# Retention scores in three split passes, a later place for every other head's scores, and reordered first and last steps, in a one-core decoder trunk

## The chip, the core and the metric

The kernel runs as one program on one core of a Trainium2 chip. The metric is the device time in microseconds of one launch. Before the change three runs gave 1014.38, 1014.53 and 1014.58 us; the median is 1014.53. The profile is of a further execution.

## What is computed

The reference is a two-layer decoder trunk over 256 tokens of width 1024, in float32, batch 1. Each layer adds half a SwiGLU block, a mixer and half a SwiGLU block to the residual stream x. The mixer of the first layer is retention, that of the second sliding-window attention over one shared K and V. Cut to what the change touches:

```python
q, k, v, g = split(h @ w_in)                  # 4 heads, q and k 256 wide, v and g 512 wide
q = rotate(q); k = rotate(k) * 256 ** -0.5    # pairs turned by an angle per token
# in chunks of 128 tokens; together with the state it is, per head:
scores = q @ k.T * decay                      # decay[n, m] = gamma ** (n - m) for n >= m, else 0
out = scores @ v
out = out * rsqrt(mean(out * out) + eps) * silu(g)
x = x + out @ w_out
```

The kernel computes the whole 256 by 256 causal block of scores at once, without a state. SwiGLU is `(silu(h @ w_gate) * (h @ w_up)) @ w_out` with an inner width of 2816, of 22 blocks of 128.

## The kernel before

**Layout and products.** x is kept transposed, as eight tiles of 128 features by 256 tokens. Matmuls with weights keep float32 accuracy by splitting: each operand is a high part in float32r and a remainder, low = value - high, also in float32r. One 128 by 128 block of weights costs two matmuls: its high part against the 512 columns [high | low] of the activations, and its low part against the 256 high columns (`weight_block`). `whole_block` does the same in three matmuls of 256 columns that add up in one half of the bank, so that no two halves have to be added afterwards. `token_block` has the tokens in the rows of the result and takes three matmuls of 512 columns.

**Weights.** They come in units of up to 128 by 2048, in one sequence for the whole program, into four slots. SyncE loads unit u once the low part of unit u - 4 exists. ScalarE makes the high part (`split` in its block, L343) and waits for TensorE to be done with unit u - 4; VectorE makes the remainder (`split`, L663). Each engine's order of work is written out by hand, and each engine executes its list strictly in that order.

**Retention.** A head c has six units: queries, keys, half of the gate, two units of values, and the other half of the gate. TensorE goes through them in this order (`ret_head`, L1443), with the scores behind the first value unit, and ends with the values times the scores (float32r in three passes for the first 128 keys, plain float32 for the other 128). Queries, keys and gate halves use banks 0 to 3 in pairs. Each pair of banks is emptied in two steps: ScalarE copies the low halves into tmp (`lo_half`, L474), VectorE adds the high halves (`add_halves`, L929) and raises pair_free. TensorE waits for pair_free before it writes the pair again, and the next head's queries wait for the last `add_halves` of this head. The values wait for the masked scores and for v_lo, the remainder of v (L974).

VectorE's list for head c, other than the first: add_halves(0), rotate the queries (L935 to L939), split of the second value unit, add_halves(1), rotate the keys, norm_y of head c - 1 (eleven small operations for the norm, from L997, then two over 1024 columns, L1001 and L1007), split of the second gate unit, store_y (L1013), add_halves(2) and its scaling, two splits for the next head, mask and split of the scores (L968 to L971), v_lo, a split, add_halves(3) and its scaling (L944), a split. ScalarE's list: lo_half(0), split, lo_half(1), split, lo_half(2), split, store_y, split, two copies of the values, gate, split, lo_half(3), split, gate, and the squares of the head's output (L504), into y_sq. POOL sums these squares (from L1213 to L1198) and TensorE sums them over the partitions in the next head's key unit.

**The first steps.** ScalarE splits the first two units in quarters (L626), unit 2 in two halves (L631), then squares x in four operations (L634); VectorE makes the remainders (L1147, L1156), then the sum of the squares in three additions (`first_sums`, L1130 to L1132), then unit 3's remainder.

**The last steps.** The last tile of the last output projection, tile 7, goes through `whole_block` for all 22 blocks into bank 5, and VectorE adds it to x in one operation (`last_tile`, L846). The tile before it uses bank 4.

Of the kernel before, what the change touches and what calls it, by code (L numbers as in the profile page):

```python
# [20 lines left out]
F32 = mybir.dt.float32  # L21
F32R = mybir.dt.float32r
# [6 lines left out]
P = 128  # L29
T = 256  # L30
# [28 lines left out]

WARM_UP = 10  # L60
SLOTS = 4
UNIT = 2048
# [61 lines left out]
def trunk(nc, x_t, gains, w_in, w_out, w_ret, w_ret_out, w_kv, w_q, w_o, rot, decay, rope, head_gains,  # L124
# [14 lines left out]
    q_rot = at("q_rot", [P, 2, T], F32, big + 32768)  # L139
    k_rot = at("k_rot", [P, 2, T], F32, big + 34816)  # L140
    v_hi = at("v_hi", [P, DV], F32R, big + 36864)
    v_nat = at("v_nat", [P, DV], F32, big + 38912)
# [29 lines left out]
    y_f = at("y_f", [P, 4, T], F32, misc)  # L172
    y_sq = at("y_sq", [P, 4, T], F32, misc + 4096)
    rope_raw = at("rope_raw", [P, 2, 2, HD], F32, misc)
    gain_raw = at("gain_raw", [P, 2, 2, HD], F32, misc + 1024)
# [48 lines left out]
    tile_done, out_lo_half, x_done = sem("tile_done"), sem("out_lo_half"), sem("x_done")  # L224
    pair_lo_half, pair_free = sem("pair_lo_half"), sem("pair_free")
    rot_ready, v_copied, v_split = sem("rot_ready"), sem("v_copied"), sem("v_split")
    score_done, masked, pv_done = sem("score_done"), sem("masked"), sem("pv_done")
# [14 lines left out]
    dve_chain, pool_chain, act_chain = sem("dve_chain"), sem("pool_chain"), sem("act_chain")  # L242
    stored = sem("stored")

# [29 lines left out]
    with nc.Block() as block:  # L274
# [57 lines left out]
        def _(act):  # L332
# [129 lines left out]
            def ret_head(c):  # L462
# [13 lines left out]
                def silu(j):  # L476
# [4 lines left out]
                    nc.scalar.activation(gate[:, 2 * (j - 2):2 * (j - 2) + 2, :], t, ACT.Silu).then_inc(g_silu, 1)  # L481

                lo_half(0)
                split(u + 4)
                lo_half(1)
                split(u + 5)
                lo_half(2)
                split(u + 6)
# [83 lines left out]
            def attention():  # L572
# [40 lines left out]
                for d in range(DT):  # L613
                    h_hi_tile(ATT + 1, d)
                    if d in (4, 7):
                        split(v + {4: 2, 7: 3}[d])

            act.dma_start(gain[:], gains).then_inc(gains_loaded, 16)
            act.dma_start(x[:, 1, :], x_t[1, :, :]).then_inc(x_loaded[1], 16)
            act.wait_ge(ones_ready, 1)  # L620
            nc.scalar.activation(col_t[:, 0:1], ones[:, 0:1], ACT.Copy)
            for d in range(DT):
                s, cols = quarter(d)
                h_hi_tile(0, d)
                act.wait_ge(first_landed[d] if d % 4 < 3 else landed[s], 16)
                nc.scalar.activation(w_hi[:, s, cols], stage[:, s, cols], ACT.Copy).then_inc(  # L626
                    first_hi if d % 4 < 3 else hi_ready, 1)
            for q in range(2):
                act.wait_ge(landed[2] if q else half_landed, 16)
                cols = slice(q * UNIT // 2, (q + 1) * UNIT // 2)  # L630
                nc.scalar.activation(w_hi[:, 2, cols], stage[:, 2, cols], ACT.Copy).then_inc(  # L631
                    hi_ready if q else half_hi, 1)
            for k in range(4):
                nc.scalar.activation(x_sq[:, 2 * k:2 * k + 2, :], x[:, 2 * k:2 * k + 2, :],  # L634
                                     ACT.Square).then_inc(x_squared, 1)
            split(3)
# [16 lines left out]
        def _(dve):  # L653
# [189 lines left out]
            def last_tile():  # L843

                dve.wait_ge(used, UNITS)
                nc.vector.scalar_tensor_tensor(x[:, 7, :], ps[:, 5, 0:T], 0.5, x[:, 7, :], ALU.mult,  # L846
                                               ALU.add).then_inc(x_done, 1)

# [71 lines left out]
            def ret_head(c):  # L920
# [11 lines left out]
                def rotate(j, dst, cs):  # L932
# [58 lines left out]

            def norm_y(c):

# [5 lines left out]
                dve.wait_ge(sum_read, n)  # L999
                rsqrt(n_v[:], n_t[:], r_head[:])  # L1000
                chain.step(nc.vector.tensor_tensor(y_f[:].rearrange("p (b a) n -> p b a n", b=2),  # L1001
                                                   ps[:, 5:7, :].rearrange("p b (a n) -> p b a n", a=2),
# [23 lines left out]
            def retention():  # L1026
                for c in range(HEADS_R):
                    ret_head(c)
                last_head_sum()
                norm_y(HEADS_R - 1)  # L1030
                store_y(HEADS_R - 1)
# [51 lines left out]
            def attention():  # L1083
# [56 lines left out]
            for d in range(DT):  # L1140
# [85 lines left out]
        def _(pe):  # L1226
# [123 lines left out]
            def ffn(f):  # L1350
# [19 lines left out]
                if f == 3:  # L1370
                    out_tile(f, 0, pairs)
                    out_tile(f, 1, pairs, whole_block)

# [14 lines left out]

            def out_tile(f, d, i, block=weight_block):

# [3 lines left out]
                for part in range(2):  # L1394
                    u = u0 + 2 * d + part
                    pe.wait_ge(lo_ready, u + 1 + 4 * i)
                    for b in range(FT // 2):
                        k = FT // 2 * part + b
                        if d == 0 and k in (0, 10, 18, 20):

                            pe.wait_ge(a_ready, CREDIT + GROUPS * f + {0: 5, 10: 9, 18: 10, 20: 11}[k])
                        last = block(4 + d, u % SLOTS, b, act_t[:, k, :], k == 0, k == FT - 1)
                    last.then_inc(used, 1)
# [39 lines left out]
            def ret_head(hh, i):  # L1443
# [11 lines left out]
                for part in range(2):  # L1455
# [347 lines left out]
```

## Time and profile before

| | |
|---|---|
| median of three runs | 1014.53 us |
| the profiled execution | 1015.04 us, of which the span from first to last instruction is 1013.2 |
| TensorE matmuls busy | 1008.8 us (100% of the span) |
| VectorE busy | 791.3 us (78%) |
| ScalarE busy | 497.2 us (49%) |
| POOL busy | 101.4 us (10%) |
| granted TensorE clock, mean | 1.000 of 2.4 GHz |
| HBM traffic | 182 GB/s over the span |

How to read it: PE is TensorE's matmuls, PEld its weight loads, DVE is VectorE, ACT ScalarE, POOL GpSimd and SP SyncE; SPq and PEq are the sequencers. L1228 is the helper through which nearly all matmuls go, so they are told apart by their operands. A float32 matmul appears as two records. Matmul ends are modelled, and neighbouring records overlap; the distance between starts is what a matmul costs in a stream. In a timeline, equal instructions next to each other are merged into one line with a count, and the bracket gives the engine's idle time before the line and what ended it. A line without a bracket followed its predecessor with hardly a pause.

### The profile page before, as it was taken

How to read it: one execution, taken by the hardware profiler on the slowest of the kernel's cores; microseconds unless marked ns; L12 is line 12 of the kernel's file. 1: busy time of each engine (PE TensorE's matmuls, PEld its weight loads, DVE VectorE, ACT ScalarE, POOL GpSimd, SP SyncE). 2: the span in 40 equal slices, each digit the busy share in tenths (PEclk: the TensorE clock that was granted, in tenths of full speed). 3: DMA queues.
4: the chain of work that ended last, by engine and by line, in shares of the span. 5: the costliest groups of instructions: out<-in, count | busy, mean ns of one | idle time of the engine just before them, and what ended most of it. 6: DMA issues, size and time to landing. Idle time of an engine off the chain costs nothing.

```text
span 1013.2 us, 15870 instructions
## 1 busy us (share of the span) xinstructions
PE 1008.8 (100%) x5932; PEld 886.0 (87%) x5932; DVE 791.3 (78%) x898; ACT 497.2 (49%) x541; POOL 101.4 (10%) x103
## 2 busy tenths in 40 slices
PE   9999999999999999999999999999999999999998
PEld 8888888888888888888888888888897898888888
DVE  6987866797897878777777787787778977977743
ACT  7455434544443354454444454464447945544432
POOL 0000013201101052000013100001220041000000
PEclk9999999999999999999999999999999999999999
DMA  8665456653553544555455645535562345544461
GB/s 338 253 225 189 136 175 211 246 195 117 215 186 111 194 169 180 214 184 184 149 176 199 246 166 207 188 133 172 187 247 111 112 161 186 208 168 167 160 190 63
DMA packets 32295, 185.31 MB, mean 183 GB/s; under 512 B 3840, under 2 KB 6400, under 8 KB 16128
## 3 DMA queue, kind: packets, MB, share of 16 engines
q1 hardware_dynamic: 31968, 184.64, 51.0%
q8 instruction: 23, 0.38, 0.1%
q10 hardware_dynamic: 288, 0.16, 0.1%
q14 instruction: 16, 0.13, 0.0%
HBM read 183.73 MB, written 1.05 MB: 182 GB/s over the span
## 4 chain that ended last, share of the span: by engine, by line
PE 97%; DMA 1%; SPq 1%; DVE 0%; ACT 0%; issue 0%; DVEq 0%
PE ps L1228 97%; DMA stage<-w_in_dram 1%; PE ps L1599 1%; SPq L297 0%; SPq L295 0%; DVE w_lo L663 0%; ACT x_sq L634 0%; PE ps L1566 0%; DVE x_sq L1130 0%; ACT w_hi L631 0%; DVE x_sq L1131 0%; PE ps L1558 0%; SPq L304 0%; SPq L300 0%; DVE sq_sum L1132 0%
## 5 line engine op out<-in xcount | busy, mean ns | idle before, releaser
L1228 PE MATMUL ps<-h,w_hi 128*128 128x512 f32 x1664 | 556.3, 393 | 0.3 <-DVE w_lo L663 0.2
L1228 PE MATMUL ps<-h,w_lo 128*128 128x256 f32 x1664 | 430.4, 279 | 0.0
L663 DVE TENSOR_TENSOR w_lo<-stage,w_hi 128x2048 fp32r<-128x2048 f32 (+1 forms) x190 | 398.8, 2108 | 25.3 <-ACT w_hi L343 25.0
L1228 PEld LDWEIGHTS ps<-h,w_hi 128*128 128x128 f32 x1664 | 309.9, 188 | 67.7 <-DVE w_lo L663 0.4
L343 ACT ACTIVATE w_hi<-stage 128x2048 fp32r<-128x2048 f32 (+1 forms) x190 | 326.7, 1728 | 4.9 <-PE ps L1228 4.7
L1228 PEld LDWEIGHTS ps<-h,w_lo 128*128 128x128 f32 x1664 | 301.8, 189 | 3.5
L1228 PE MATMUL ps<-act_t,w_hi 128*128 128x512 f32 (+1 forms) x726 | 240.0, 386 | 0.0
L1228 PE MATMUL ps<-act_t,w_lo 128*128 128x256 f32 x704 | 189.9, 279 | 0.0
L1228 PEld LDWEIGHTS ps<-act_t,w_hi 128*128 128x128 f32 x726 | 134.4, 188 | 28.4
L375 ACT ACTIVATE tmp<-ps 128x1024 f32<-128x1024 f32 x44 | 45.1, 1026 | 189.7 <-PE ps L1228 189.7
L1228 PEld LDWEIGHTS ps<-act_t,w_lo 128*128 128x128 f32 x704 | 130.3, 189 | 0.3
L745 DVE TENSOR_TENSOR tmp<-ps,tmp 128x1024 f32<-128x1024 f32 x44 | 53.8, 1223 | 68.2 <-ACT tmp L375 68.2
L408 ACT ACTIVATE tmp<-ps 128x256 f32<-128x256 f32 x39 | 14.8, 380 | 118.7 <-PE ps L1228 118.7
L1228 PE MATMUL ps<-w_hi,h 128*128 128x512 f32 x192 | 60.3, 395 | 0.0
L791 DVE SCALAR_TENSOR_TENSOR tmp<-ps,tmp 128x256 f32<-128x256 f32 x39 | 16.4, 422 | 54.0 <-ACT tmp L408 54.0
L380 ACT ACTIVATE tmp<-tmp 128x512 f32<-128x512 f32 x44 | 27.9, 633 | 62.2 <-DVE tmp L751 62.2
L751 DVE TENSOR_TENSOR tmp<-tmp,r_row 128x1024 f32<-128x1024 f32 x44 | 53.9, 1226 | 1.5
L1175 POOL TENSOR_TENSOR sq_sum<-x 128x256 f32<-128x256 f32 x5 | 3.1, 614 | 478.6 <-DVE x L793 415.5
L1228 PE MATMUL ps<-y_t,w_hi 128*128 128x512 f32 x128 | 43.3, 392 | 0.0
L1184 POOL TENSOR_TENSOR sq_sum<-sq_sum,sq 128x256 f32<-128x256 f32 x31 | 42.9, 1383 | 2.4
L1181 POOL TENSOR_TENSOR sq<-x 128x256 f32 x31 | 31.2, 1007 | 113.7 <-DVE x L793 112.1
L1228 PEld LDWEIGHTS ps<-w_hi,h 128*128 128x128 f32 x192 | 35.1, 188 | 7.8 <-issue 0.7
(182 smaller groups left out, 766.6 us busy)
## 6 DMA issues: line engine op xcount, KB each, us to landing
stage<-w_in_dram SPq DMA_DIRECT2D x85, 1024.0 KB, 4.8
stage<-w_out_dram SPq DMA_DIRECT2D x64, 704.0 KB, 4.1
stage<-w_ret_dram SPq DMA_DIRECT2D x24, 1024.0 KB, 4.8
stage<-w_ret_out_dram SPq DMA_DIRECT2D x8, 1024.0 KB, 4.8
stage<-w_q_dram SPq DMA_DIRECT2D x4, 1024.0 KB, 5.6
stage<-w_o_dram SPq DMA_DIRECT2D x4, 1024.0 KB, 4.8
stage<-w_in_dram SPq DMA_DIRECT2D x8, 256.0 KB, 5.0
stage<-w_in_dram SPq DMA_DIRECT2D x2, 512.0 KB, 6.8
```

The source lines that it names most:

```text
L343: nc.scalar.activation(w_hi[:, s, 0:n], stage[:, s, 0:n], ACT.Copy).then_inc(hi_ready, 1)
L375: nc.scalar.activation(t, ps[:, 4 * (g % 2):4 * (g % 2) + 4, T:2 * T], ACT.Copy).then_inc(in_lo_half, 1)
L380: nc.scalar.activation(tmp[:, g % 2, 0:512], tmp[:, g % 2, 0:512], ACT.Silu).then_inc(in_silu, 1)
L408: nc.scalar.activation(tmp[:, d % 2, 0:T], ps[:, bank, T:2 * T], ACT.Copy, scale=scale).then_inc(out_lo_half, 1)
L663: nc.vector.tensor_tensor(w_lo[:, s, 0:n], stage[:, s, 0:n], w_hi[:, s, 0:n].bitcast(F32), ALU.subtract).then_inc(lo_ready, 1)
L745: nc.vector.tensor_tensor(t, ps[:, 4 * (g % 2):4 * (g % 2) + 4, 0:T], t, ALU.add).then_inc(in_free, 1)
L751: nc.vector.tensor_tensor(t, t, same(r_row[:], 4), ALU.mult).then_inc(in_scaled, 1)
L791: chain.step(nc.vector.scalar_tensor_tensor(t, ps[:, bank, 0:T], scale, t, ALU.mult, ALU.add))
L1181: nc.gpsimd.tensor_tensor(sq[:].rearrange("p (a n) -> p a n", a=1), x[:, ds(i + 1, 1), :], x[:, ds(i + 1, 1), :], ALU.mult).then_inc(sq_do ...
L1184: nc.gpsimd.tensor_tensor(sq_sum[:], sq_sum[:], sq[:], ALU.add).then_inc(sum_added, 1)
L1228: return nc.tensor.matmul(out_, w, x_, start=start, stop=stop)
L1599: last = nc.tensor.transpose(ps[:, P_T_BANKS[e][r], q * P:(q + 1) * P], s[:, h0 + head, kb * P:(kb + 1) * P], ident[:])
```

## The change

There are three parts.

1. *First steps.* Two of the four squares of x move ahead of ScalarE's work on unit 2, and the addition of these two pairs moves ahead of VectorE's work on unit 2.
2. *Last steps.* Tile 7 takes `weight_block` for 18 blocks, into both halves of bank 5, and `whole_block` for the last four, into bank 4. VectorE adds the two halves of bank 5 to x while the four blocks run, and bank 4 at the end.
3. *Scores of retention.* The product of the first 128 keys with all 256 queries is made in float32r in three passes, high by high, high by low and low by high. ScalarE makes the high parts q_hi and k_hi and keeps a float32 copy of the later 128 queries, q_late; VectorE makes the low parts, in place of q_rot and of the first half of k_rot. The product of the later 128 keys with q_late stays float32. q_hi, k_hi and q_late lie where y_sq lies, so they wait for POOL's sum of the head before. The norm of head c - 1 (`head_norm`) is cut off `norm_y` and stands ahead of `keys_lo`. Heads 0 and 2 (hh = 0) have their scores behind the second value unit, heads 1 and 3 behind the first as before. In head 0 VectorE's split of the second value unit moves ahead of the rotation of the keys.

```diff
@@ ScalarE, ret_head(c) @@
+                def queries_hi():
+                    act.wait_ge(rot_ready, 2 * c + 1)
+                    act.wait_ge(sum_added, added_for(RET) + c)
+                    nc.scalar.activation(q_late[:], q_rot[:, :, P:T], ACT.Copy)
+                    nc.scalar.activation(q_hi[:], q_rot[:], ACT.Copy).then_inc(rot_hi_ready, 1)
+                def keys_hi():
+                    act.wait_ge(rot_ready, 2 * c + 2)
+                    nc.scalar.activation(k_hi[:], k_rot[:, :, 0:P], ACT.Copy).then_inc(rot_hi_ready, 1)
                 lo_half(0)
                 split(u + 4)
                 lo_half(1)
+                if c:
+                    queries_hi()
                 split(u + 5)
-                lo_half(2)
+                if c:
+                    keys_hi()
+                    lo_half(2)
+                else:
+                    queries_hi()
+                    lo_half(2)
+                    keys_hi()
                 split(u + 6)
@@ ScalarE, start @@
+            for k in range(2):
+                x_squares(k)
             for q in range(2):
...
-            for k in range(4):
-                nc.scalar.activation(x_sq[:, 2 * k:2 * k + 2, :], x[:, 2 * k:2 * k + 2, :],
-                                     ACT.Square).then_inc(x_squared, 1)
+            for k in range(2, 4):
+                x_squares(k)
             split(3)
@@ VectorE, last_tile @@
+                dve.wait_ge(paired_done, 1)
+                for part in halves(5):
+                    chain.step(add_part(part))
                 dve.wait_ge(used, UNITS)
-                nc.vector.scalar_tensor_tensor(x[:, 7, :], ps[:, 5, 0:T], 0.5, x[:, 7, :], ALU.mult,
-                                               ALU.add).then_inc(x_done, 1)
+                add_part(ps[:, 4, 0:T]).then_inc(x_done, 1)
@@ VectorE, ret_head(c) @@
+                def queries_lo():
+                    dve.wait_ge(rot_hi_ready, 2 * c + 1)
+                    nc.vector.tensor_tensor(q_lo[:], q_rot[:], q_hi[:].bitcast(F32), ALU.subtract).then_inc(rot_lo_ready, 1)
+                def keys_lo():
+                    dve.wait_ge(rot_hi_ready, 2 * c + 2)
+                    nc.vector.tensor_tensor(k_lo, k_rot[:, :, 0:P], k_hi[:].bitcast(F32),
+                                            ALU.subtract).then_inc(rot_lo_ready, 1)
...
                 if c:
                     rotate(0, q_rot, q_cs)
                     split(u + 4)
+                    queries_lo()
                     add_halves(1)
                     rotate(1, k_rot, ret_cs)
+                    head_norm(c - 1)
+                    keys_lo()
                     norm_y(c - 1)
...
                     add_halves(1)
                     rotate(0, q_rot, q_cs)
+                    split(u + 4)
                     rotate(1, k_rot, ret_cs)
-                    split(u + 4)
+                    queries_lo()
+                    keys_lo()
                     split(u + 5)
@@ VectorE, start @@
+            def half_sums(k):
+                dve.wait_ge(x_squared, 2 * k + 2)
+                chain.step(nc.vector.tensor_tensor(x_sq[:, 4 * k:4 * k + 2, :], x_sq[:, 4 * k:4 * k + 2, :],
+                                                   x_sq[:, 4 * k + 2:4 * k + 4, :], ALU.add))
             def first_sums():
-                dve.wait_ge(x_squared, 4)
-                half = x_sq[:, 0:4, :]
-                chain.step(nc.vector.tensor_tensor(half, half, x_sq[:, 4:8, :], ALU.add))
-                chain.step(nc.vector.tensor_tensor(x_sq[:, 0:2, :], x_sq[:, 0:2, :], x_sq[:, 2:4, :], ALU.add))
+                half_sums(1)
+                chain.step(nc.vector.tensor_tensor(x_sq[:, 0:2, :], x_sq[:, 0:2, :], x_sq[:, 4:6, :], ALU.add))
...
+            half_sums(0)
             for q in range(2):
@@ TensorE, last_tile (in place of out_tile(f, 1, pairs, whole_block)) @@
+                for k in range(FT):
+                    u, b = u0 + k // (FT // 2), k % (FT // 2)
+                    if b == 0:
+                        pe.wait_ge(lo_ready, u + 1)
+                    if k < PAIRED:
+                        last = weight_block(5, u % SLOTS, b, act_t[:, k, :], k == 0, k == PAIRED - 1)
+                    else:
+                        if k == PAIRED:
+                            last.then_inc(paired_done, 1)
+                            pe.wait_ge(x_done, DT * FFN_NORM[3] + 9)
+                        last = whole_block(4, u % SLOTS, b, act_t[:, k, :], k == PAIRED, k == FT - 1)
@@ TensorE, ret_head(hh, i) @@
-                    if part == 0:
-                        pe.wait_ge(rot_ready, 2 * c + 2)
-                        for kb in range(2):
-                            for e in range(2):
-                                last = matmul(ps[:, 4, T * kb:T + P * kb], k_rot[:, e, kb * P:(kb + 1) * P],
-                                              q_rot[:, e, kb * P:T], e == 0, e == 1)
+                    if part == 1 - hh:
+                        pe.wait_ge(rot_lo_ready, 2 * c + 2)
+                        for e in range(2):
+                            matmul(ps[:, 4, 0:T], k_hi[:, e, :], q_hi[:, e, :], e == 0, False)
+                            matmul(ps[:, 4, 0:T], k_hi[:, e, :], q_lo[:, e, :], False, False)
+                            matmul(ps[:, 4, 0:T], k_lo[:, e, :], q_hi[:, e, :], False, e == 1)
+                        for e in range(2):
+                            last = matmul(ps[:, 4, T:T + P], k_rot[:, e, P:T], q_late[:, e, :], e == 0, e == 1)
                         last.then_inc(score_done, 1)
```

## Rows read from the trace of the kernel before

**Rows 1.** The page, its parts 1 (busy time) and 4 (chain).

```profile
PE 1008.8 (100%) x5932; PEld 886.0 (87%) x5932; DVE 791.3 (78%) x898; ACT 497.2 (49%) x541; POOL 101.4 (10%) x103
...
PE 97%; DMA 1%; SPq 1%; DVE 0%; ACT 0%; issue 0%; DVEq 0%
```

**Rows 2.** Waits of TensorE: in total, times, longest.

```profile
PE ps L1228 <- DVE w_lo L663: 0.2, 1, 0.2
```

**Rows 3.** Timeline of the start: start, us, line, operation, [idle before, what ended it].

```profile
14.31 1.06 ACT L631 ACTIVATE w_hi<-stage 128x1024 fp32r<-128x1024 f32 x1 [1.05 <-DMA stage<-w_in_dram]
...
16.55 2.18 ACT L634 ACTIVATE x_sq<-x 128x512 f32<-128x512 f32 x4
...
18.76 1.23 DVE L1130 TENSOR_TENSOR x_sq<-x_sq 128x1024 f32<-128x1024 f32 x1 [0.85 <-ACT x_sq L634]
...
23.50 1.21 PE L1228 MATMUL ps<-h,w_hi 128*128 128x512 f32 x4 [0.23 <-DVE w_lo L663]
```

**Rows 4.** Timeline of the end.

```profile
1000.83 0.39 PE L1228 MATMUL ps<-act_t,w_hi 128*128 128x512 f32 x1
...
1002.22 0.40 PE L1228 MATMUL ps<-act_t,w_hi 128*128 128x256 f32 x2
...
1009.76 0.40 PE L1228 MATMUL ps<-act_t,w_hi 128*128 128x256 f32 x2
...
1010.32 0.42 DVE L846 SCALAR_TENSOR_TENSOR x<-ps,x 128x256 f32<-128x256 f32 x1 [6.60 <-PE ps L1228]
```

**Rows 5.** Timeline of TensorE, retention head 1, from the scores to the next head.

```profile
250.00 1.47 PE L1228 MATMUL ps<-q_rot,k_rot 128*128 128x256 f32 x8
251.22 0.71 PE L1228 MATMUL ps<-w_hi,h 128*128 128x512 f32 x2
...
262.34 0.28 PE L1228 MATMUL ps<-s_hi,v_hi 128*128 128x256 f32 x1
...
263.78 1.06 PE L1228 MATMUL ps<-s_mask,v_nat 128*128 128x128 f32 x8
264.59 1.17 PE L1228 MATMUL ps<-h,w_hi 128*128 128x512 f32 x4
```

**Rows 6.** Timeline of ScalarE, head 1, the second low half.

```profile
239.17 0.60 ACT L474 ACTIVATE tmp<-ps 128x512 f32<-128x512 f32 x1 [3.41 <-PE ps L1228]
```

**Rows 7.** Timeline of POOL, end of the sum over head 0.

```profile
232.65 0.74 POOL L1198 TENSOR_TENSOR sq_parts<-sq_all,sq_parts 128x256 fp32r<-128x256 f32 x1
```

**Rows 8.** Timeline of VectorE, head 1.

```profile
233.98 0.69 DVE L929 TENSOR_TENSOR tmp<-ps,tmp 128x512 f32<-128x512 f32 x1 [3.83 <-ACT tmp L474]
...
236.90 2.29 DVE L663 TENSOR_TENSOR w_lo<-stage,w_hi 128x2048 fp32r<-128x2048 f32 x1
239.80 0.69 DVE L929 TENSOR_TENSOR tmp<-ps,tmp 128x512 f32<-128x512 f32 x1 [0.60 <-ACT tmp L474]
240.53 0.69 DVE L935 TENSOR_TENSOR rot_a<-tmp,ret_cs 128x512 f32<-128x512 f32 x1
241.14 0.42 DVE L936 TENSOR_TENSOR rot_b<-tmp,ret_cs 128x256 f32<-128x256 f32 x1
241.47 0.42 DVE L937 TENSOR_TENSOR rot_b<-tmp,ret_cs 128x256 f32<-128x256 f32 x1
...
260.56 0.68 DVE L974 TENSOR_TENSOR v_lo<-ps,v_hi 128x512 fp32r<-128x512 f32 x1
261.16 2.28 DVE L663 TENSOR_TENSOR w_lo<-stage,w_hi 128x2048 fp32r<-128x2048 f32 x1
263.36 0.68 DVE L929 TENSOR_TENSOR tmp<-ps,tmp 128x512 f32<-128x512 f32 x1
```

**Rows 9.** Timeline of VectorE, head 0: key rotation and last addition.

```profile
209.25 0.69 DVE L935 TENSOR_TENSOR rot_a<-tmp,ret_cs 128x512 f32<-128x512 f32 x1
...
226.06 0.69 DVE L929 TENSOR_TENSOR tmp<-ps,tmp 128x512 f32<-128x512 f32 x1 [0.27 <-ACT tmp L474]
```

**Rows 10.** Timeline of TensorE, first matmuls of head 1.

```profile
227.48 1.86 PE L1228 MATMUL ps<-h,w_hi 128*128 128x512 f32 x7
```

More of the change, by code:

```diff
@@ L60 @@
 WARM_UP = 10
+PAIRED = FT - 4
 SLOTS = 4
@@ L140, in trunk @@
     k_rot = at("k_rot", [P, 2, T], F32, big + 34816)
+    q_lo = at("q_lo", [P, 2, T], F32R, big + 32768)
+    k_lo = at("k_lo", [P, 2, T], F32R, big + 34816)[:, :, 0:P]
     v_hi = at("v_hi", [P, DV], F32R, big + 36864)
@@ L173, in trunk @@
     y_sq = at("y_sq", [P, 4, T], F32, misc + 4096)
+    q_hi = at("q_hi", [P, 2, T], F32R, misc + 4096)
+    k_hi = at("k_hi", [P, 2, P], F32R, misc + 6144)
+    q_late = at("q_late", [P, 2, P], F32, misc + 7168)
     rope_raw = at("rope_raw", [P, 2, 2, HD], F32, misc)
@@ L225, in trunk @@
     pair_lo_half, pair_free = sem("pair_lo_half"), sem("pair_free")
+    rot_hi_ready, rot_lo_ready = sem("rot_hi_ready"), sem("rot_lo_ready")
     rot_ready, v_copied, v_split = sem("rot_ready"), sem("v_copied"), sem("v_split")
@@ L242, in trunk @@
     dve_chain, pool_chain, act_chain = sem("dve_chain"), sem("pool_chain"), sem("act_chain")
-    stored = sem("stored")
+    paired_done, stored = sem("paired_done"), sem("stored")
     def halves(banks):
@@ L616, in attention, with x_squares @@
                         split(v + {4: 2, 7: 3}[d])
+            def x_squares(k):
+                nc.scalar.activation(x_sq[:, 2 * k:2 * k + 2, :], x[:, 2 * k:2 * k + 2, :],
+                                     ACT.Square).then_inc(x_squared, 1)
             act.dma_start(gain[:], gains).then_inc(gains_loaded, 16)
@@ L843, in last_tile, with add_part @@
             def last_tile():
+                def add_part(part):
+                    return nc.vector.scalar_tensor_tensor(x[:, 7, :], part, 0.5, x[:, 7, :], ALU.mult, ALU.add)
+                dve.wait_ge(paired_done, 1)
+                for part in halves(5):
+                    chain.step(add_part(part))
                 dve.wait_ge(used, UNITS)
-                nc.vector.scalar_tensor_tensor(x[:, 7, :], ps[:, 5, 0:T], 0.5, x[:, 7, :], ALU.mult,
-                                               ALU.add).then_inc(x_done, 1)
+                add_part(ps[:, 4, 0:T]).then_inc(x_done, 1)
             def rope_(src, a, b, n, which, t):
@@ L990, in last_head_sum, with head_norm @@
                                         ALU.subtract).then_inc(sum_added, 1)
-            def norm_y(c):
+            def head_norm(c):
                 n = sums_before(RET) + 1 + c + 1
@@ L1000, in norm_y @@
                 rsqrt(n_v[:], n_t[:], r_head[:])
+            def norm_y(c):
                 chain.step(nc.vector.tensor_tensor(y_f[:].rearrange("p (b a) n -> p b a n", b=2),
@@ L1029, in retention @@
                 last_head_sum()
+                head_norm(HEADS_R - 1)
                 norm_y(HEADS_R - 1)
@@ L1371, in ffn @@
                     out_tile(f, 0, pairs)
-                    out_tile(f, 1, pairs, whole_block)
+                    last_tile()
             def out_tile_in_passes(f, d, i):
@@ L1387, in out_tile_in_passes, with last_tile, out_tile @@
                     last.then_inc(used, 1)
-            def out_tile(f, d, i, block=weight_block):
+            def last_tile():
+                u0 = FIRST["out", 3] + 14
+                pe.wait_ge(x_done, DT * FFN_NORM[3] + 8)
+                for k in range(FT):
[9 more added lines that the diff above has]
+                        last = whole_block(4, u % SLOTS, b, act_t[:, k, :], k == PAIRED, k == FT - 1)
+                    if b == FT // 2 - 1:
+                        last.then_inc(used, 1)
+            def out_tile(f, d, i):
                 m, u0 = FFN_NORM[f], FIRST["out", f]
@@ L1401, in out_tile @@
                             pe.wait_ge(a_ready, CREDIT + GROUPS * f + {0: 5, 10: 9, 18: 10, 20: 11}[k])
-                        last = block(4 + d, u % SLOTS, b, act_t[:, k, :], k == 0, k == FT - 1)
+                        last = weight_block(4 + d, u % SLOTS, b, act_t[:, k, :], k == 0, k == FT - 1)
                     last.then_inc(used, 1)
```

## The prediction, made before the changed kernel was run

> **What bounds the kernel now.** I read the page first: TensorE is busy for the whole span, and 97% of the chain that ended last is its matmuls [rows 1]. A stage where another engine ends last would show as a wait of TensorE, so its waits came next: beyond the wait for the constants at the very start there is one, of 0.2 us [rows 2]. So the time is the sum of TensorE's matmuls, and every other engine's work is hidden under them. That reading has a trap: hidden does not say by how much. In the retention heads, where the change adds work to VectorE and ScalarE, I therefore laid the timelines of the engines side by side and looked for the slack: when VectorE releases TensorE, against when TensorE gets there.
>
> The trace is of an execution of 1015.04 us (span 1013.2). The median of the runs is 1014.53, 0.51 below; I sum against 1015.04 and take 0.51 off at the end. A measurement of this kernel can tell about 0.2%, 2 us, from no change.
>
> **Start.** ScalarE waits 1.05 us for unit 2's first half and squares x only behind its second half. The half sum on VectorE therefore starts at 18.76, unit 3's remainder behind it, and TensorE waits for that until 23.50, 0.23 us by its idle column [rows 3]. Two squares take 1.1 us (four take 2.18), the length of ScalarE's gap, and their half sum fits the gap of VectorE that ends with the remainder of unit 2. The other half sum then comes at about 17.9, behind squares that end at 17.7, and unit 3's remainder about 1 us sooner, more than the wait is long. **-0.23 us**, and no more, because behind that wait TensorE has none for the rest of this stage.
>
> **End.** The last 22 blocks go in three matmuls of 256 columns: the first starts at 1002.22, the last at 1009.76, so 0.359 us each. The four blocks ahead of them, in one matmul of 512 and one of 256, take (1002.22 - 1000.83)/4 = 0.348 [rows 4]. Eighteen change form: 18 x 0.011 = **-0.20 us**. The two new additions into x cost 0.42 us each, as the one at 1010.32 does, and run under the four blocks left (1.44 us); without that cover they would put 0.9 on the end. The new wait for tile 6's addition, whose bank the four blocks take, has eighteen blocks of time to be met.
>
> **Scores.** They hold TensorE from 250.00 to 251.22, 1.22 us [rows 5]. The four float32 matmuls of 128 columns behind the values (eight records) take 264.59 - 263.78 = 0.81, 0.20 each. Two of that kind stay, 0.41, so the two of 256 columns cost 0.81. In their place come six float32r matmuls of 256 columns at (263.78 - 262.34)/12 = 0.12: 0.72. That saves 0.09 per head, 0.4 in all, if nothing else ends later. Setting the scores of heads 0 and 2 behind the second value unit has no price of its own: VectorE's masking, which reads them, is itself late (below).
>
> **The split, on ScalarE and VectorE, in head 1.** ScalarE starts the second low half at 239.17 [rows 6]; four squares of that width in 2.18 us, the last 0.63 long, make 0.52 from start to start, so its next instruction starts at about 239.68. There the change puts q_late and q_hi, ahead of all else on ScalarE. POOL's sum, which they wait for too, ends at 233.4 [rows 7], no hindrance. For q_late, half as wide, I take 0.30 (bounds 0.26, half of the price of 512, and 0.52, all of it); it lies nearer to the half, since most of an operation's time goes with its width. q_hi takes 0.63. It ends at 240.6.
>
> VectorE is free sooner. Its weight split starts at 236.90 and takes 2.20 (261.16 to 263.36), to 239.1; before, it then added the halves at 239.80, as soon as the low half was there [rows 8]. Now queries_lo stands ahead of that addition and cannot start before 240.63. It takes 0.61 (512 wide, with a successor that needs nothing of it: 240.53 to 241.14), so the addition starts at 241.24, 1.44 late. keys_lo takes 0.33 more (256 wide: 241.14 to 241.47). Its operand k_hi is made by ScalarE under the head norm, a chain of eleven operations that now stands ahead of keys_lo, so there is no wait. **1.77 late** from there.
>
> From 240.53 on to the scaling behind 263.36 VectorE's timeline of this head has no idle time, so nothing makes the 1.77 good. Late next are the masks, the value remainder v_lo (it ends at 260.56 + 0.68 + 1.77 = 263.0) and the head's last addition (263.36 + 0.68 + 1.77 = 265.8). TensorE waits for both: it needs v_lo at 262.34 less the 0.09 saved, and the last addition, which frees banks 0 and 1 for the next head's queries, at 264.59 less 0.09 [rows 5]. So there are two new waits: 0.8 us ahead of the values, and 0.55 behind them. The next head starts at 265.84 for 264.59: **+1.25 us**, the saving included. Of the 1.77 about 0.5 was slack; the rest is TensorE's.
>
> Each head's VectorE work begins with an addition that comes from TensorE's query unit, 3.8 us idle before it in head 1 [rows 8]. So lateness doesn't pile up from head to head, and it isn't made good inside one either. Heads 2 and 3 repeat the pattern instruction for instruction; behind head 3 the output projection waits for the same last addition. **3 x 1.25 = +3.75.** Head 2's scores, moved or not, are done before its mask starts.
>
> **Head 0** is different. There the change puts a weight split ahead of the key rotation (at 209.25 before [rows 9]). It covers the wait for q_hi, and queries_lo covers k_hi, so only 0.61 + 0.33 = 0.94 is added. The head's last addition waited 0.27 for ScalarE; back to back it would have begun at 225.8, now at 226.7, and ends at 227.4. TensorE started the next head at 227.48 [rows 10] and would come 0.09 sooner. Even: **-0.06**.
>
> Sum: -0.23 - 0.20 - 0.06 + 3.75 = +3.26. 1015.04 + 3.26 = 1018.3, less 0.51: **1017.8**.
>
> With q_late and the successions at their lower bounds a head loses 1.15; with q_late at 0.52 and both subtractions at the price of an operation that is waited for (0.73, from 239.80 to 240.53, and 0.46 for 256) it loses 1.7. So this case's own range is 1017.4 to 1019.2.
>
> **Rivals.**
> 1. *All hidden (not slower).* VectorE's additions stay within the slack and only TensorE's own work counts: -0.23 - 0.20 - 0.4 = -0.8, 1013.7. It decides at 0.5 us per head, from the end of the last addition (264.04) to 264.59. For it: VectorE is busy for 78% of the span, and TensorE shows no wait in these heads. Against it: 24 us of VectorE without a gap. Chance 0.14.
> 2. *q_hi is early.* If VectorE did not wait for ScalarE, only 0.94 is added and 0.45 lost per head: 1.35 - 0.49 = +0.9, 1015.4. Against it: q_hi follows the second low half on ScalarE, which can't start before TensorE ends the key unit. Chance 0.08.
> 3. *Every added VectorE operation costs its full length and a gap*, 0.73 and 0.46 in place of 0.61 and 0.33: 0.25 more per head, 1018.6. The trace has both prices [rows 8]: 0.73 behind 239.80, where the next operation waits for the result, and 0.61 behind 240.53, where it doesn't. The Trainium skill's page "VectorE: DVE Perf Modes", section "The DRAIN you can't avoid", says that the next operation does not start until the pipeline is empty, and that leaving out semaphores doesn't change it; by it the dear price would hold in both places, and the 0.61 of the rows speaks against it. Chance 0.08.
> 4. *Heads 1 and 3 wait at the scores.* rot_lo is there at 249.4 + 0.1, TensorE at 250.0; a lateness beyond 0.5 shows as a wait there, but takes as much from the two waits behind it. The time stays: part of the forecast.
>
> **How the numbers follow.** The forecast has 0.70. The range, 1015.2 to 1019.3, takes in rivals 2 and 3 and leaves out rival 1. Slower by over 0.2% (above 1016.6): 0.70 + 0.08, less 0.02 for values between rival 2 and the forecast, 0.76. Within 0.2%: rivals 1 and 2 mostly, 0.20. Faster: 0.04, since all savings together don't reach 2 us.
>
> **What would show it.** Right: TensorE's waits list VectorE's v_lo and its addition of halves, three of each, some 0.8 and 0.5 us; VectorE idles some 1.5 us ahead of queries_lo in heads 1 to 3; the scores take 1.13; the wait at the start is gone; the last 22 blocks take 7.7 us. Wrong: no TensorE wait in the heads, queries_lo starting where the weight split ends, or heads 37.0 us apart where I expect 38.4.

## The result, and the profile after

The changed kernel takes **1018.18 us** (median of 7 runs, 1017.65 to 1018.33) where the kernel before took 1014.53 beside it: a ratio of 1.0036, 95% interval 1.0027 to 1.0046, so 3.65 us slower. 1017.8 was predicted, in a range of 1015.2 to 1019.3. The profiled execution took 1018.14 us, with a span of 1016.2.

The page of the changed kernel, its parts 1 and 4, answers to [rows 1]:

```profile
PE 1008.9 (99%) x5922; PEld 885.1 (87%) x5922; DVE 795.7 (78%) x909; ACT 502.8 (49%) x553; POOL 100.5 (10%) x103
...
PE 92%; DVE 6%; issue 1%; ACT 0%; ACTq 0%; DVEq 0%
```

TensorE is as busy as before. Its share of the chain fell from 97% to 92%, and VectorE's rose from 0% to 6%. The waits of TensorE (in total, times, longest) say where:

```profile
PE ps L1292 <- DVE v_lo L1029: 2.8, 3, 0.9
...
PE ps L1292 <- DVE tmp L968: 0.2, 1, 0.2
```

VectorE's own waits, from 225 to 345 us:

```profile
DVE q_lo L985 <- ACT q_hi L495: 4.3, 3, 1.4
```

Three waits for v_lo, one in each of heads 1 to 3, and in each of the same heads VectorE waits 1.4 us for ScalarE's q_hi. The timeline of VectorE in head 1 answers to [rows 8]:

```profile
236.03 2.29 DVE L696 TENSOR_TENSOR w_lo<-stage,w_hi 128x2048 fp32r<-128x2048 f32 x1
239.75 0.69 DVE L985 TENSOR_TENSOR q_lo<-q_rot,q_hi 128x512 fp32r<-128x512 f32 x1 [1.44 <-ACT q_hi L495]
240.36 0.68 DVE L968 TENSOR_TENSOR tmp<-ps,tmp 128x512 f32<-128x512 f32 x1
...
248.20 0.42 DVE L990 TENSOR_TENSOR k_lo<-k_rot,k_hi 128x256 fp32r<-128x256 f32 x1
248.54 1.22 DVE L1059 TENSOR_TENSOR y_f<-ps,r_head 128x1024 f32<-128x1024 f32 x1
...
261.45 0.69 DVE L1029 TENSOR_TENSOR v_lo<-ps,v_hi 128x512 fp32r<-128x512 f32 x1
...
264.25 0.69 DVE L968 TENSOR_TENSOR tmp<-ps,tmp 128x512 f32<-128x512 f32 x1
```

The last additions of heads 2 and 3:

```profile
302.81 0.68 DVE L968 TENSOR_TENSOR tmp<-ps,tmp 128x512 f32<-128x512 f32 x1
...
341.27 0.68 DVE L968 TENSOR_TENSOR tmp<-ps,tmp 128x512 f32<-128x512 f32 x1
```

ScalarE in head 1, against [rows 6]:

```profile
238.30 0.60 ACT L481 ACTIVATE tmp<-ps 128x512 f32<-128x512 f32 x1 [3.41 <-PE ps L1292]
238.79 0.41 ACT L494 ACTIVATE q_late<-q_rot 128x256 f32<-128x256 f32 x1
239.10 0.62 ACT L495 ACTIVATE q_hi<-q_rot 128x512 fp32r<-128x512 f32 x1
```

And TensorE from the first matmul of head 1 to the output projection, against [rows 5, 10]:

```profile
226.62 2.54 PE L1292 MATMUL ps<-h,w_hi 128*128 128x512 f32 x10
...
249.12 0.28 PE L1292 MATMUL ps<-q_hi,k_hi 128*128 128x256 f32 x1
...
249.84 0.61 PE L1292 MATMUL ps<-q_late,k_rot 128*128 128x128 f32 x4
250.20 0.70 PE L1292 MATMUL ps<-w_hi,h 128*128 128x512 f32 x2
...
262.39 0.36 PE L1292 MATMUL ps<-s_hi,v_hi 128*128 128x256 f32 x1 [0.92 <-DVE v_lo L1029]
262.59 0.28 PE L1292 MATMUL ps<-s_lo,v_hi 128*128 128x256 f32 x1
...
263.89 1.05 PE L1292 MATMUL ps<-s_mask,v_nat 128*128 128x128 f32 x8
265.18 3.00 PE L1292 MATMUL ps<-h,w_hi 128*128 128x512 f32 x12 [0.23 <-DVE tmp L968]
...
303.62 0.72 PE L1292 MATMUL ps<-h,w_hi 128*128 128x512 f32 x2
...
342.01 1.19 PE L1292 MATMUL ps<-y_t,w_hi 128*128 128x512 f32 x4
```

The starts of the heads are the best ruler here. Head 1 lasts from 226.62 to 265.18, 38.56 us for 264.59 - 227.48 = 37.11 before. Heads 2 and 3 last 38.44 and 38.39, where they lasted 37.11 and 37.10. Head 0 lasts 37.00 in both kernels (189.62 to 226.62, before 190.48 to 227.48). Together the four are **4.07 us** longer.

Read the chain in head 1 from the top. ScalarE makes q_late and q_hi behind the second low half, and q_hi ends at 239.72. VectorE's split has long ended, and queries_lo starts at 239.75. The addition of halves behind it starts 240.36 - 226.62 = 13.74 into the head, against 239.80 - 227.48 = 12.32 before: 1.42 late, and 0.34 more behind keys_lo. v_lo ends at 262.14, and TensorE starts the values at 262.39. The last addition ends at 264.94, and TensorE starts the next head at 265.18. In head 2 that pair is 303.49 and 303.62, in head 3 341.95 and 342.01.

The start, TensorE's timeline against [rows 3]:

```profile
21.37 1.09 PE L1292 MATMUL ps<-h,w_hi 128*128 128x512 f32 x4
...
22.77 1.09 PE L1292 MATMUL ps<-h,w_hi 128*128 128x512 f32 x4
```

The same view of the kernel before, around the row with the wait in [rows 3]:

```profile
17.50 1.09 PE L1228 MATMUL ps<-h,w_hi 128*128 128x512 f32 x4
...
21.71 1.09 PE L1228 MATMUL ps<-h,w_hi 128*128 128x512 f32 x4
...
25.27 0.58 PE L1228 MATMUL ps<-h,w_hi 128*128 128x512 f32 x1
```

From 21.37 to 22.77 it is 1.40 us where 23.50 - 21.71 = 1.79 went by with the wait in it, and the matmuls from 22.77 take 1.65 (the next group starts at 24.42) where those from 23.50 took 1.77: -0.51 in all. The end, VectorE against [rows 4]:

```profile
1011.88 0.88 DVE L880 SCALAR_TENSOR_TENSOR x<-ps,x 128x256 f32<-128x256 f32 x2 [4.94 <-PE ps L1292]
1013.38 0.42 DVE L880 SCALAR_TENSOR_TENSOR x<-ps,x 128x256 f32<-128x256 f32 x1 [0.61 <-PE ps L1292]
```

From the first matmul of the last tile (1005.44) to this final addition it is 7.94 us, against 1010.32 - 1002.22 = 8.10: -0.16. The sum is 4.07 - 0.51 - 0.16 = +3.4. The two profiled spans differ by 3.0 because the execution of before was already 0.34 later at 17.50 us, ahead of anything that the change does to TensorE; that execution was 0.51 above its own median. The medians differ by 3.65; where the 0.25 beyond +3.4 lies, the two traces do not show.

### The profile page after: what moved, and what is told of

Its sections match the earlier page's. It is cut to its first block, busy times and chain, and to the rows that moved or that the text cites. A ratio compares the mean times of both kernels' runs of the same rounds, so it can differ in the third digit from the quotient of the medians.

```text
span 1016.2 us, 15883 instructions
## 1 busy us (share of the span) xinstructions
PE 1008.9 (99%) x5922; PEld 885.1 (87%) x5922; DVE 795.7 (78%) x909; ACT 502.8 (49%) x553; POOL 100.5 (10%) x103
## 3 DMA queue, kind: packets, MB, share of 16 engines
HBM read 183.73 MB, written 1.05 MB: 182 GB/s over the span
## 4 chain that ended last, share of the span: by engine, by line
PE 92%; DVE 6%; issue 1%; ACT 0%; ACTq 0%; DVEq 0%
PE ps L1292 92%; DVE w_lo L696 2%; PE ps L1683 1%; DVE y_f L1065 0%; DVE y_f L1059 0%; DVE tmp L968 0%; DVE y_t L1071 0%; DVE n_t L709 0%; DVE r_head L710 0%; DVE n_t L708 0%; DVE rot_a L974 0%; DVE q_lo L985 0%; DVE tmp L994 0%; DVE v_lo L1029 0%; PE ps L1650 0%
## 5 line engine op out<-in xcount | busy, mean ns | idle before, releaser
L1292 PE MATMUL ps<-act_t,w_hi 128*128 128x512 f32 x708 | 239.8, 391 | 0.0
L1292 PEld LDWEIGHTS ps<-act_t,w_hi 128*128 128x128 f32 x708 | 132.1, 187 | 29.2
L1248 POOL TENSOR_TENSOR sq_sum<-sq_sum,sq 128x256 f32<-128x256 f32 x31 | 45.3, 1461 | 2.4
L753 DVE SCALAR_TENSOR_TENSOR h<-x,gain,h 128x256 fp32r<-128x256 f32 (+1 forms) x48 | 32.5, 677 | 10.3 <-ACT h L361 10.3
```

The lines of the kernel that those rows point to most:

```text
L753: nc.vector.scalar_tensor_tensor(h[:, ds(d + per * i, 1), T:2 * T], x[:, ds(d + per * i, 1), :], gain[:, ds(m * DT + d + per * i, 1)], h[: ...
L1248: nc.gpsimd.tensor_tensor(sq_sum[:], sq_sum[:], sq[:], ALU.add).then_inc(sum_added, 1)
L1292: return nc.tensor.matmul(out_, w, x_, start=start, stop=stop)
```

## The experiments

All diffs are against the changed kernel and cut to the lines that matter; where an experiment builds on experiment 1, the moved lo_half(1) is mostly not shown again. "Head n" is the distance from the start of its queries on TensorE to the next head's.

**1. ScalarE makes q_hi first.** The theory: what costs is the place of queries_hi behind the second low half, not the added work.

```diff
-                lo_half(1)
                 if c:
                     queries_hi()
+                lo_half(1)
                 split(u + 5)
```

> ScalarE makes q_late and q_hi ahead of its second low half in heads 1 to 3; nothing else differs from the changed kernel. Lateness theory: VectorE's idle 1.44 us ahead of q_lo goes, queries_lo fits into the 0.6 us in which VectorE waited for the low half before, only keys_lo (0.34) is left, which is under the slack of about 0.5, so TensorE waits nowhere in the heads and the heads are 37.0 us apart: 1013.3 to 1013.9 us, below both kernels. Rival, the added VectorE work itself is what costs: 0.94 per head stays late, 1015.5 to 1016.5. Rival, the cost lies in TensorE's new passes or in the two ends: 1018 as it is.

Measured: 1013.91 us (11 runs, before 1014.53), ratio 0.9994, 0.9985 to 1.0003: 4.3 below the changed kernel. TensorE's waits list nothing in the heads, which last 37.16, 36.99 and 36.96. VectorE's timeline in head 1:

```profile
236.11 2.29 DVE L696 TENSOR_TENSOR w_lo<-stage,w_hi 128x2048 fp32r<-128x2048 f32 x1
238.32 0.68 DVE L985 TENSOR_TENSOR q_lo<-q_rot,q_hi 128x512 fp32r<-128x512 f32 x1
239.00 0.69 DVE L968 TENSOR_TENSOR tmp<-ps,tmp 128x512 f32<-128x512 f32 x1
```

The addition starts 239.00 - 226.66 = 12.34 into the head, as before the change (12.32): queries_lo fits into the 0.60 that VectorE stood idle there [rows 8]. Only keys_lo's 0.34 is left. All the loss in the heads came from the order of ScalarE's list. Whether the kernel is now faster than before, the interval does not settle.

**2. VectorE adds the halves before queries_lo.** The wait for q_hi stays, but nothing that TensorE needs stands behind it for long.

```diff
                     split(u + 4)
-                    queries_lo()
                     add_halves(1)
+                    queries_lo()
                     rotate(1, k_rot, ret_cs)
```

> VectorE adds the second halves ahead of queries_lo in heads 1 to 3. Lateness theory: the addition starts with the low half as before, queries_lo right behind it and behind q_hi, so the key rotation is 0.7 late in place of 1.45, and with keys_lo the last addition 1.07 late; less the slack 0.5, plus about 0.24 for a restart of TensorE behind a wait, 0.8 per head is lost: 1015.3 to 1016.4. Rival, any wait for q_hi costs the same: 1018. Rival, TensorE's passes or the ends: 1018.

Measured: 1016.24 us (10 runs, before 1014.53), ratio 1.0017, 1.0008 to 1.0027. Heads 1 to 3 last 37.92, 37.79 and 37.74. The waits of TensorE and VectorE:

```profile
PE ps L1292 <- DVE v_lo L1029: 0.8, 3, 0.3
...
DVE q_lo L985 <- ACT q_hi L495: 0.6, 3, 0.2
```

VectorE's wait is nearly gone, yet half of the loss stays: here the two subtractions lie behind the addition with all their length, 0.61 + 0.34, and a wait of 0.20, while the idle 0.60 ahead of the addition is idle again. The subtraction has to come while VectorE would wait anyway.

**3. The first and last steps alone.** The retention code of the kernel before, with the other two parts of the change.

```diff
-                if c:
-                    queries_hi()
                 split(u + 5)
...
-                    if part == 1 - hh:
-                        pe.wait_ge(rot_lo_ready, 2 * c + 2)
...
+                    if part == 0:
+                        pe.wait_ge(rot_ready, 2 * c + 2)
```

> The two ends of the change alone, retention computed and ordered as before (the norm's cut into two functions has no effect on the order). Lateness theory: the start's wait of TensorE is 0.5 us by the distance of its matmuls and the end saves 0.15: 1013.7 to 1014.1, no wait in the heads. Rival, the ends cost something: above 1014.5.

Measured: 1013.74 us (11 runs, before 1014.53), ratio 0.9993, 0.9984 to 1.0002. The heads are back at 37.01, 37.10, 37.11 and 37.11. So the two ends gain about 0.8 by the medians, in line with the 0.51 + 0.16 of the traces, though the interval takes in no change, and the retention part alone loses 1018.18 - 1013.74 = 4.4.

**4. The slack that is left.** Experiment 1 with one more VectorE operation, 512 wide, that nobody reads.

```diff
                 add_halves(2)
                 scale_gate(2)
+                if c:
+                    nc.vector.tensor_tensor(rot_a[:], rot_b[:], rot_b[:], ALU.add)
```

> As e1, with one more VectorE operation of 512 columns (0.61) in heads 1 to 3, its result unused. Lateness theory: 0.34 + 0.61 = 0.95 late against a slack of about 0.5, so about 0.45 and a restart of 0.24 per head are lost again: 1015.0 to 1016.0, with waits of TensorE for the last addition of the halves, and hardly any for v_lo. Rival, VectorE has more slack than the trace's distances say: 1013.3 to 1013.9, as e1.

Measured: 1015.71 us (10 runs, before 1014.53), 1.8 above experiment 1. The heads last 37.77, 37.60 and 37.56: 0.61 longer each, the whole price of such an operation. Experiment 1 has no slack left. Yet the waits view names a single wait in these heads:

```profile
PE ps L1294 <- DVE tmp L968: 0.2, 1, 0.2
```

1.8 us are lost and 0.2 is listed; the distance between the heads shows what the idle column does not. Part of it is a wait for v_lo, of which hardly any was expected: in head 1 the values start 261.85 - 226.86 = 34.99 into the head, for 261.38 - 226.66 = 34.72 in experiment 1.

**5. The last addition ahead of a weight split.** Were the second wait due to VectorE's order, it should go.

```diff
-                split(u + 8)
                 add_halves(3)
                 scale_gate(3)
+                split(u + 8)
                 split(u + 9)
```

> The changed kernel with VectorE's last addition of the halves ahead of the weight split that follows v_lo, in all heads. The lateness itself stays. Theory of two waits in a row, values for v_lo and next head for the last addition: the second goes and the first stays, so heads 1 to 3 last 38.0 us (38.4 to 38.6 before this edit, 37.1 originally) and head 0 gains 0.1: 1016.4 to 1016.9, with TensorE's waits for v_lo as before, 0.9 each, and none for the addition. Rival, one wait is behind both, so that what goes at one place comes back at the other: 1018.

Measured: 1017.56 us (7 runs, before 1014.25), ratio 1.003, 1.0019 to 1.0042: a miss, 0.7 above the expected range. TensorE's waits:

```profile
PE ps L1292 <- DVE v_lo L1029: 2.7, 3, 0.9
...
PE ps L1292 <- POOL sq_parts L1262: 0.3, 1, 0.3
```

Heads 2 and 3 last 38.09 and 38.10, 0.3 shorter than in the changed kernel: the second wait was real and is gone. Head 1 gains nothing (38.61): TensorE there waits for POOL's sum of the head before, which the next experiment but one explains.

**6. All scores behind the first value unit**, with q_hi first as in experiment 1. Is the new place of every other head's scores worth anything?

```diff
-                    if part == 1 - hh:
+                    if part == 0:
                         pe.wait_ge(rot_lo_ready, 2 * c + 2)
```

> As e1, with the scores of all heads behind the first value unit. Theory: head 2's place is worth nothing, since its mask starts later anyway; in head 0 k_lo ends 1.8 us after TensorE reaches that place, and TensorE waits there some 2.0 us for it: 1015.4 to 1016.1, that wait in head 0 alone. Rival, the place is worth nothing in head 0 either, the wait being paid back later in the head: 1013.9.

Measured: 1015.57 us (11 runs, before 1014.25), ratio 1.0012, 1.0003 to 1.0021. TensorE's timeline in head 0:

```profile
214.13 0.39 PE L1292 MATMUL ps<-q_hi,k_hi 128*128 128x256 f32 x1 [1.69 <-DVE k_lo L990]
```

Head 0 lasts 38.80, 1.8 more than with the later place. Head 2 lasts 37.02 for 36.99. The later place saves head 0 these 1.8 us, since VectorE's queries_lo and keys_lo come late there, and with q_hi first it does nothing for head 2.

**7. Experiments 1 and 5 together.** Experiment 1 left 0.15, 0.19 and 0.08 us ahead of heads 1 to 3 beyond the 0.81 of the last float32 matmuls; an earlier addition should take them away.

```diff
-                lo_half(1)
                 if c:
                     queries_hi()
+                lo_half(1)
...
-                split(u + 8)
                 add_halves(3)
                 scale_gate(3)
+                split(u + 8)
```

> e1's and e5's orders together. Theory: what e1 left are gaps of 0.15, 0.19 and 0.08 us at the starts of heads 1, 2 and 3, where TensorE came just ahead of the last addition; they go, and all four heads last 36.8 to 37.0 us, so that the scores' whole 0.4 us are gained: 1013.3 to 1013.7, the best of all. Rival, those gaps are no waits but belong to the change from float32 to float32r matmuls: as e1, 1013.9.

Measured: 1015.86 us (11 runs, before 1014.25), ratio 1.0015, 1.0006 to 1.0024: a miss, over 2 above what was expected. The small gaps did go (all 0.81), so they had been waits. But the heads last 37.47, and TensorE waits for something else:

```profile
PE ps L1292 <- POOL sq_parts L1262: 0.8, 3, 0.3
PE ps L1292 <- DVE sq_parts L1044: 0.4, 1, 0.4
```

POOL's and VectorE's timelines at the turn from head 1 to head 2:

```profile
265.29 1.48 POOL L1277 TENSOR_TENSOR y_sq<-y_sq 128x512 f32<-128x512 f32 x1 [31.96 <-ACT y_sq L531]
266.85 2.67 POOL L1281 TENSOR_TENSOR sq_all<-y_sq 128x256 f32<-128x256 f32 x1
...
263.34 5.58 DVE L696 TENSOR_TENSOR w_lo<-stage,w_hi 128x2048 fp32r<-128x2048 f32 x2
```

In experiment 1 the second POOL operation fell into VectorE's idle time:

```profile
267.73 0.74 POOL L1281 TENSOR_TENSOR sq_all<-y_sq 128x256 f32<-128x256 f32 x1
```

Moving both splits behind the addition puts them beside POOL's sum. That operation then takes 2.67 for 0.74, and the two splits 5.58 where two in a row take 2.20 + 2.28 [rows 8]. The sum comes late for the next head's key unit. This is also the wait of experiment 5, where only the sum over head 0 took so long (2.67 us at 230.40).

**8. POOL makes k_lo**, in all heads, with q_hi first. VectorE is rid of the 0.34.

```diff
                     head_norm(c - 1)
-                    keys_lo()
                     norm_y(c - 1)
...
                     queries_lo()
-                    keys_lo()
                     split(u + 5)
...
+                pool.wait_ge(rot_hi_ready, 2 * c + 2)
+                nc.gpsimd.tensor_tensor(k_lo, k_rot[:, :, 0:P], k_hi[:].bitcast(F32),
+                                        ALU.subtract).then_inc(rot_lo_ready, 1)
```

> As e1, with k_lo made by POOL, which is idle then, in all heads; VectorE's list is then that of before plus queries_lo, which e1 hides in a wait. Theory: VectorE's last 0.34 us of lateness go, so the gaps of 0.15, 0.19 and 0.08 us at the starts of heads 1 to 3 go too, heads last 36.8 to 37.0 us, 0.3 to 0.4 below e1: some 1.0 us below the kernel before, 1013.2 to 1013.6 against 1014.3 to 1014.5. Rival, POOL's subtraction slows VectorE's small operations beside it (as e7's second sum of POOL took 2.67 us beside weight splits, for 0.74 in e1), and nothing is gained over e1 or something lost: 1013.8 to 1015.

Measured: 1013.61 us (11 runs, before 1014.52), ratio 0.9992, 0.9983 to 1.0001. Heads 1 to 3 last 36.97, 36.94 and 36.95, but head 0 37.21. There POOL's operation runs beside a split:

```profile
212.60 0.80 POOL L1268 TENSOR_TENSOR k_lo<-k_rot,k_hi 128x256 fp32r<-128x256 f32 x1 [19.18 <-ACT k_hi L500]
...
212.11 0.69 DVE L985 TENSOR_TENSOR q_lo<-q_rot,q_hi 128x512 fp32r<-128x512 f32 x1
212.72 2.83 DVE L696 TENSOR_TENSOR w_lo<-stage,w_hi 128x2048 fp32r<-128x2048 f32 x1
```

2.83 for 2.28: the same disturbance, seen from VectorE's side.

**9. The same, with head 0's k_lo left on VectorE.**

```diff
                     head_norm(c - 1)
-                    keys_lo()
                     norm_y(c - 1)
...
+                if c:
+                    pool.wait_ge(rot_hi_ready, 2 * c + 2)
+                    nc.gpsimd.tensor_tensor(k_lo, k_rot[:, :, 0:P], k_hi[:].bitcast(F32),
+                                            ALU.subtract).then_inc(rot_lo_ready, 1)
```

> As e8, with k_lo back on VectorE in head 0 alone. In e8, head 0's k_lo on POOL ran beside a weight split of VectorE, which took 2.83 us in place of 2.29, and TensorE's gap at the start of head 1 was 1.17 us where its matmuls need 0.81. Theory of two engines slowing each other: the split takes 2.29 again, the gap is 0.96 or less as in e1, head 0 lasts 37.0 us in place of 37.2, the other heads 36.95 as in e8: 0.2 below e8 by the trace of the heads, which the times can hardly tell, 1013.2 to 1013.6. Rival, head 0's gap came of something else: 37.2 us again.

Measured: **1013.49 us** (11 runs, 1013.0 to 1013.97; before 1014.48), ratio 0.9991, 0.9982 to 1.0, the lowest of all. Heads: 37.00, 36.96, 36.95, 36.95. The split is back at its price. Behind head 0 the four float32 matmuls still take 0.96 to the next head; behind heads 1 to 3 they take 0.83 (263.43 - 262.60), 0.81 and 0.81, so that hardly any wait is left there:

```profile
213.60 2.28 DVE L696 TENSOR_TENSOR w_lo<-stage,w_hi 128x2048 fp32r<-128x2048 f32 x1
...
262.60 1.06 PE L1297 MATMUL ps<-s_mask,v_nat 128*128 128x128 f32 x8
263.43 0.94 PE L1297 MATMUL ps<-h,w_hi 128*128 128x512 f32 x3
```

By the heads this is 0.46 better than before, most of the saving of the narrow scores at last: 148.32 - 147.86. With the ends' 0.67 it makes 1.1; the medians differ by 1.0. The interval reaches 1.0, so the gain is small and not settled by it, and the 0.12 to experiment 8 can't be told from nothing.

**10. The changed kernel again**, unedited, on the chip of experiment 9, so that the two stand side by side.

> The changed kernel as it is, on the same chip as e9, for a comparison within one chip. It should be 4.1 to 4.6 us above e9 by every theory; its trace shows how far the first microseconds, and with them the sum, vary from execution to execution: head 0's queries between 189.1 and 190.1.

Measured: 1017.92 us (6 runs, before 1014.48), ratio 1.0034, 1.0022 to 1.0046, 4.43 above experiment 9. Heads 38.57, 38.44 and 38.38 repeat the first profile.

## Why the prediction was right

**The mechanism** was the forecast's. VectorE's lateness of 1.77 per head was measured as 1.76: the last addition ends 264.94 - 226.62 = 38.32 into head 1, against 264.04 - 227.48 = 36.56. Its pieces too: q_late takes 0.31 from start to start (0.30 taken, bounds 0.26 and 0.52), q_hi 0.62, queries_lo 0.61, keys_lo 0.34, VectorE's wait 1.44 (some 1.5 expected). Experiment 1 takes the wait away and with it the loss.

**The size per head** was low: +1.45, +1.33 and +1.29 where 1.25 was forecast. The mis-sized term is TensorE's restart. I let it begin 0.04 behind VectorE's end; behind the last addition it began 0.24 later in head 1, 0.13 in head 2 and 0.06 in head 3. With the lateness that gives each head to 0.01: 36.56 + 1.76 + 0.24 = 38.56, 36.55 + 1.76 + 0.13 = 38.44 and 36.56 + 1.77 + 0.06 = 38.39. So of the slack that [rows 5] seemed to show in head 1, 264.59 - 264.04 = 0.55, only 0.31 was usable; in heads 2 and 3 the restart left more of it, which is why they lose less.

**The two waits** were forecast as 0.8 and 0.55. The values start 35.77 into the head for 34.86, 0.91 late; with the 0.14 that the scores save, the first wait is 1.05. From there to the next head it is 2.79 for 2.25; 0.08 of this is a slower first matmul (0.20 to the next start, where the others take 0.12), and 0.46 the second wait. I expected the view to list three of each; it lists three and one, because the ends of matmuls are modelled and overlap what follows. The second waits of heads 2 and 3, 0.35 and 0.28, are seen in distances alone, 1.16 and 1.09 us for the four float32 matmuls that take 0.81.

**Scores:** 250.20 - 249.12 = 1.08, a saving of 0.14 where 0.09 was forecast. **Head 0:** 0.00 for -0.06; its last addition ends at 226.49, TensorE follows at 226.62, and the 0.15 that the scores save there goes into that wait. **End:** -0.16 for -0.20. **Start:** -0.51 for -0.23. Here the error is the same as at the restart: I took the idle column's 0.23 for the whole wait, and the distances held twice that. The errors offset each other in part, +0.38 in the heads and -0.28 at the start, so the sum came nearer than its terms by luck.

**Rival 1** (all hidden) fell: the lateness is more than three times the 0.5 a head that it allowed. Without the wait for q_hi the times come near its own: experiment 1, with the same work, measured -0.6, and experiment 9, with part of it on POOL, -1.0, for the -0.8 that it gave. **Rival 2** (q_hi early) fell by VectorE's 1.44 us of waiting; experiment 1 builds what it described, and gives 1013.9, below its 1015.4, because I overlooked that queries_lo would then fill the 0.60 that VectorE is idle there. **Rival 3** (the dear price) fell by the rows: 239.75 to 240.36 is 0.61, and 248.20 to 248.54 is 0.34, both shorter than the operations' own 0.69 and 0.42. The section of the Trainium skill's page "VectorE: DVE Perf Modes" that I named for it, "The DRAIN you can't avoid", also says that an operation that is not held back starts earlier; the trace agrees with that half of it, so the page alone did not speak for the dear price in both places. **Rival 4** (a wait at the scores) did not show: k_lo is ready at 248.62, TensorE at 249.12.

## What to carry to other kernels

When TensorE is busy for 99% of the span, ask of every operation added to another engine what stands behind it in that engine's list, and whether its input is ready when its turn comes: here two copies on ScalarE, 0.93 us a head, cost 1.4 us a head in one place and hardly anything one line earlier. Look for idle time that already exists on the engine (VectorE's 0.60) and put the new operation there, input first. Measure such losses by distances between starts, and count the restart, here up to 0.24 us, when you judge slack. Where an operation moves to POOL, look at what VectorE runs beside it.

## What the runs showed of the hardware

**TensorE starts some time after its release** by VectorE, and the time differs from place to place: 0.25 to 0.27 us behind v_lo in heads 1 to 3 (262.14 to 262.39 in head 1); behind the last addition 0.24 at the end of head 1 (264.94 to 265.18), 0.13 at the ends of heads 0 and 2 (303.49 to 303.62) and 0.06 at the end of head 3 (341.95 to 342.01). Experiments 2, 4 and 10 repeat all of these within 0.02. Why they differ is open. A wait that the idle column gives as 0.23 cost 0.48.

**VectorE and POOL make each other wait**, both ways: 0.74 became 2.67 on POOL, 4.48 became 5.58 and 2.28 became 2.83 on VectorE. By the rows they take turns. POOL's operation of 256 columns ends 0.60 behind the VectorE instruction during which it began, whether it lasted 2.67 (269.52 behind 268.92, experiment 7) or 0.80 (213.40 behind 212.80, experiment 8). VectorE's split ends 2.15 behind the POOL operation that held it up (268.92 behind 266.77, and 215.55 behind 213.40). So what such a meeting costs is what is left of the other's instruction.

The Trainium skill's page "GPSIMD Engine Reference", section "8. Key points", says that the two share their SBUF interfaces and collide where VectorE's instruction has two SBUF inputs or is in a 2-port mode. The trace agrees as far as it goes: the splits read stage and w_hi, and q_lo's subtraction reads q_rot and q_hi, while in experiment 9 POOL's k_lo took 0.74 beside operations of VectorE that read at most one operand in SBUF. One of these was held up all the same:

```profile
242.19 0.74 POOL L1276 TENSOR_TENSOR k_lo<-k_rot,k_hi 128x256 fp32r<-128x256 f32 x1 [9.66 <-ACT k_hi L500]
...
242.61 0.47 DVE L701 TENSOR_SCALAR r_head<-n_v 128x256 int32<-128x256 int32 x1
```

L701 takes 0.29 in the changed kernel. In which mode it ran the rows do not say, and whether the number of inputs decides, and not the width, wasn't tried alone.

**The first microseconds vary.** Head 0's queries start between 188.93 and 190.13 us over the eleven profiles of the changed kernel and the experiments, which run the same code up to there. All of that lies in the first 25 us: from the first matmul on sq_sum, at 23.48 to 24.69, it is 165.44 or 165.45 in each. So single executions compare well in one stage and badly by their spans.
